# Shifting the order of TensorE's work in a hybrid mixer: paired output moved into the next head's query projection

## What was changed

`paired_out` of a head moves from the end of its rg projection to a place after the fifth matmul of the next head's q projection; for the last head it stands at the end of rg. The turned rows and most sums of columns stand one to ten dense matmuls later than before, and the decayed products are closer together. The last `decayed_out` calls come three matmuls into k. Only TensorE's order changes: no other engine's program is touched.

```diff
                 else:
-                    dense(q, 0, 3)
+                    dense(q, 0, 5)
+                    paired_out(i - 1)
+                    dense(q, 5, 13)
                     column_sums(NORM_D[i - 1])
-                    dense(q, 3, 6)
+                    dense(q, 13, 15)
                     decayed_scores(i - 1, 0)
-                    dense(q, 6, 9)
+                    dense(q, 15, 17)
                     decayed_scores(i - 1, 1)
-                    dense(q, 9, 12)
+                    dense(q, 17, 20)
                     spread(NORM_D[i - 1])
-                    dense(q, 12, 15)
+                    dense(q, 20, 22)
                     decayed_scores(i - 1, 2)
-                    dense(q, 15, 17)
+                    dense(q, 22, 23)
                     decayed_out(i - 1, 0)
-                    dense(q, 17, 19)
+                    dense(q, 23, 24)
                     decayed_scores(i - 1, 3)
                     decayed_out(i - 1, 1)
-                    dense(q, 19, 24)
+                    dense(k, 0, 3)
                     decayed_out(i - 1, 2)
                     decayed_out(i - 1, 3)
-                    dense(k, 0, 4)
+                    dense(k, 3, 6)
                     column_sums(NORM_Q[i], halves)
-                    dense(k, 4, 10)
+                    dense(k, 6, 11)
                     spread(NORM_Q[i], 2)
-                    dense(k, 10, 15)
+                    dense(k, 11, 17)
                     column_sums(NORM_R[i - 1])
-                    dense(k, 15, 21)
+                    dense(k, 17, 23)
                     spread(NORM_R[i - 1])
-                    dense(k, 21, 24)
-                dense(rq, 0, 5)
+                    dense(k, 23, 24)
+                dense(rq, 0, 6)
                 column_sums(NORM_K[i], halves)
-                dense(rq, 5, 11)
+                dense(rq, 6, 12)
                 spread(NORM_K[i], 2)
-                dense(rq, 11, 17)
+                dense(rq, 12, 18)
                 paired_scores(i, 0)
-                dense(rq, 17, 24)
+                dense(rq, 18, 24)
                 paired_scores(i, 1)
                 dense(rk, 0, 8)
                 paired_scores(i, 2)
-                dense(rk, 8, 11)
+                dense(rk, 8, 14)
                 turn_row(i, 0)
-                dense(rk, 11, 19)
+                dense(rk, 14, 20)
                 paired_scores(i, 3)
-                dense(rk, 19, 22)
+                dense(rk, 20, 24)
                 turn_row(i, 1)
-                dense(rk, 22, 24)
-                dense(rg, 0, 8)
+                dense(rg, 0, 10)
                 turn_row(i, 2)
-                dense(rg, 8, 18)
+                dense(rg, 10, 21)
                 turn_row(i, 3)
-                dense(rg, 18, 23)
-                paired_out(i)
-                dense(rg, 23, 24)
+                dense(rg, 21, 24)
+                if i == HEADS - 1:
+                    paired_out(i)
```

## The program it belongs to

```python
def diff_attention(q, k, v, lam):
    # blocks of 128 queries
    def block(args):
        ...
        sc = jnp.einsum('bqhmd,bkhmd->bhmqk', q_blk, k).astype(jnp.float32) * scale
        sc = sc - slopes[None, :, None, None, None] * dist
        sc = jnp.where(dist >= 0, sc, NEG_BIG)
        p = jax.nn.softmax(sc, axis=-1)
        a = p[:, :, 0] - lam * p[:, :, 1]
        return jnp.einsum('bhqk,bkhe->bqhe', a.astype(v.dtype), v)
    ...

def hybrid_mixer(h, w_in, ret_norm, diff_q_norm, diff_k_norm,
                 lambda_q1, lambda_k1, lambda_q2, lambda_k2, diff_norm, w_out, lam_init):
    proj = h @ w_in
    ...
    rq, rk, rv, rg, dq, dk, dvv = jnp.split(proj, cuts, axis=-1)
    ro = retention(rq.reshape(shp_r), rk.reshape(shp_r), rv.reshape(shp_r))
    ro = group_norm(ro, ret_norm).reshape(b, s, RET_WIDTH).astype(h.dtype)
    ro = jax.nn.silu(rg) * ro
    dq = rms_norm(dq.reshape(shp_d), diff_q_norm)
    dk = rms_norm(dk.reshape(shp_d), diff_k_norm)
    ...
    do = diff_attention(dq, dk, dvv, lam)
    do = (rms_norm(do, diff_norm) * (1.0 - lam_init)).reshape(b, s, DIFF_WIDTH).astype(h.dtype)
    return jnp.concatenate([ro, do], axis=-1) @ w_out
```

## Baseline

| | before |
|---|---|
| median of 3 runs | 2475.71 us (2474.52 to 2475.83) |
| profiled execution, its own time | 2475.27 us |
| span of the profile | 2473.4 us |
| TensorE busy | 2365.0 us (96%) |
| ScalarE busy | 872.2 us (35%) |
| VectorE busy | 875.4 us (35%) |
| GpSimd busy | 1016.5 us (41%) |
| share of the chain that ended last: TensorE, VectorE, ScalarE | 88%, 5%, 4% |
| mean granted TensorE clock | 0.971 |

### Profiler output for the unedited kernel

One profiled execution on the slowest core, in us unless ns is written; L12 is line 12 of the kernel. 1 busy time (PEld: TensorE's weight loads), 2 busy tenths in 40 slices (PEclk: granted clock), 3 DMA queues, 4 the chain that ended last, 5 costly groups with the idle time before them and its releaser, 6 DMA issues.

```text
span 2473.4 us, 28358 instructions
## 1 busy us (share of the span) xinstructions
PE 2365.0 (96%) x10724; PEld 1854.0 (75%) x10724; DVE 875.4 (35%) x1473; ACT 872.2 (35%) x1551; POOL 1016.5 (41%) x502
## 2 busy tenths in 40 slices
PE   7999999999899999999999999999999998999997
PEld 6878887876676688788877655567778877788886
DVE  3343425033323223434131466744531122333411
ACT  4222335144424432223322345634542233222332
POOL 3434457722252354344442522142344443444444
PEclk9999999999899999999998999999999997999999
DMA  4323234322121123232340211021123231332232
GB/s 161 102 85 94 94 95 146 116 69 64 56 69 43 60 93 102 85 95 94 95 151 34 67 37 31 22 60 60 47 83 96 89 95 50 95 101 93 85 95 93
DMA packets 76444, 204.12 MB, mean 83 GB/s; under 512 B 7232, under 2 KB 26176, under 8 KB 75968
## 3 DMA queue, kind: packets, MB, share of 16 engines
q1 hardware_dynamic: 72832, 191.92, 24.8%
q10 hardware_dynamic: 3520, 10.97, 1.2%
HBM read 199.71 MB, written 2.10 MB: 82 GB/s over the span
## 4 chain that ended last, share of the span: by engine, by line
PE 88%; DVE 5%; ACT 4%; issue 1%; POOL 1%; DMA 0%; ACTq 0%; DVEq 0%; POOLq 0%
PE bank L712 15%; PE bank L713 15%; PE bank L719 15%; PE bank L984 5%; PE bank L1205 3%; PE bank L1813 3%; PE bank L1814 3%; PE bank L1818 3%; PE bank L1480 3%; PE bank L1616 2%; PE bank L1542 2%; PE bank L1569 2%; PE bank L1551 1%; PE bank L1496 1%; PE bank L1630 1%
## 5 line engine op out<-in xcount | busy, mean ns | idle before, releaser
L542 POOL TENSOR_TENSOR parts<-slot,parts 128x1024 fp32r<-128x1024 f32 (+3 forms) x322 | 703.0, 2183 | 922.3 <-ACT parts L1894 918.9
L712 PE MATMUL bank<-hhi,parts 128*128 128x512 f32 x1440 | 565.5, 393 | 13.4 <-DVE ex L2683 8.5
L713 PE MATMUL bank<-hhi,parts 128*128 128x512 f32 x1440 | 564.0, 392 | 0.0
L1894 ACT ACTIVATE parts<-slot 128x1024 fp32r<-128x1024 f32 (+2 forms) x284 | 275.0, 969 | 797.3 <-PE bank L719 731.3
L719 PE MATMUL bank<-hlo,parts 128*128 128x512 f32 x1440 | 357.3, 390 | 0.0
L712 PEld LDWEIGHTS bank<-hhi,parts 128*128 128x128 f32 x1440 | 272.6, 189 | 75.9 <-issue 15.2
L713 PEld LDWEIGHTS bank<-hhi,parts 128*128 128x128 f32 x1440 | 272.7, 189 | 56.3
L719 PEld LDWEIGHTS bank<-hlo,parts 128*128 128x128 f32 x1440 | 270.5, 188 | 56.1
L536 POOL TENSOR_TENSOR parts<-slot,lanes 128x1024 fp32r<-128x1024 f32 x44 | 87.1, 1980 | 314.9 <-PE bank L1480 151.8
L2685 DVE TENSOR_TENSOR silu<-silu,rinv 128x512 f32<-128x512 f32 x66 | 149.0, 2258 | 60.4 <-ACT silu L1939 60.4
L2683 DVE TENSOR_TENSOR ex<-bank,rinv 128x512 f32<-128x512 f32 x66 | 45.6, 692 | 287.2 <-PE bank L719 266.5
(11 more groups left out here) (485 smaller groups left out, 3796.6 us busy)
## 6 DMA issues: line engine op xcount, KB each, us to landing
slot<-w SPq DMA_DIRECT2D x264, 512.0 KB, 3.5
slot<-w SPq DMA_DIRECT2D x88, 256.0 KB, 2.7
slot<-w SPq DMA_DIRECT2D x48, 448.0 KB, 3.2
hid<-w SPq DMA_DIRECT2D x8, 512.0 KB, 3.5
x<-xT ACTq DMA_DIRECT2D x4, 512.0 KB, 9.6
hid<-headtab ACTq DMA_DIRECT2D x8, 256.0 KB, 4.0
big<-cmpw ACTq DMA_DIRECT2D x1, 2048.0 KB, 8.9
hid<-w SPq DMA_DIRECT2D x8, 256.0 KB, 2.5
```

Source lines behind the costliest of these rows:

```text
L542: pool.tensor_tensor(low, w, high.bitcast(F32), ALU.subtract).then_inc(splits, 1)
L712: pe.matmul(out, high[:, k, :], mhi[:, k, :], start=(start and k == 0), stop=False)
L713: pe.matmul(out, low[:, k, :], mhi[:, k, :], start=False, stop=False)
L1894: act.activation(parts[nth % 2][:, 0, 0:kt, :], slot[j][:, 0:kt, :], ACT.Copy).then_inc(highs, 1)
```

## Expected

TensorE was taken to bound the mixer, so only waits and the clock could move: 4.3 + 1.8 + 1.0 us from waits, 0.5 us lost, 1 us for the clock gave 6.6 us as summed there; forecast 2468 us, range 2461 to 2473.

## Measured

The edit hardly moved the run time (-0.4%).

| | before | changed |
|---|---|---|
| median on the first chip | 2473.78 us of 6 runs (2471.68 to 2475.83) | 2463.49 us of 6 runs (2461.07 to 2467.52) |
| profiled execution, its own time | 2475.27 us | 2461.33 us |
| span of the profile | 2473.4 us | 2459.5 us |
| TensorE busy | 2365.0 us | 2357.6 us |
| mean granted clock | 0.971 | 0.976 |

The ratio is 0.996, with a 95% interval of 0.9947 to 0.9973: about 10 us faster. The two profiled executions lie further apart, 13.9 us, than the medians; 2.5 us of that arose before the changed code begins (the first spread of the mixer starts at 494.26 us before and at 491.76 after; in the first 100 us of the span the granted clock was 0.95 and 0.98).

A forecast was written before the change was run, and what follows sets the result against it.

The forecast's parts named there:

- The sums for the paired norm: Paired norm's sums, heads 0 to 2: with eight dense matmuls behind the paired output the wait goes, 3 x 1.43 = 4.3 us.
- the first turned row: First turned row, four heads: three more matmuls behind rq's end, about 0.65 us against 0.44; 4 x 0.44 = 1.8 us go.
- What held the sums: Sums for the paired norm: 1.43 us wait, as ScalarE squares only after paired output and the copies of the gate's bank.
- the eight matmuls behind the paired output: Ahead of the paired norm's sums: eight dense matmuls, 1.7 us or more, remove the 1.43 us wait in three heads.
- The fourth turned row: Three more matmuls, but ScalarE's copies delayed some 0.4 us: about 0.35 of 0.72 us go, three times, 1.0 us.
- The clock: Granted clock 0.92 in a stretch beginning with a 1.43 us wait; two earlier such waits had no fall: only 1 us counted.
- The last head: Paired output stays close behind the last head's turned row, three matmuls between instead of five: 0.5 us lost.
- The strongest way to slower: Tighter weave makes ScalarE's norms late; clock falls in one or two more heads, some 3 us each, near 2482 us.

## Afterwards

### Why the prediction was right, and where its sum was short

The prediction was 2468 us, 7.7 us below the median then known (2475.71), mostly from waits that later turned rows and sums would remove. Measured was a gain of about 10 us (2463.49 against 2473.78 us in the runs taken together, ratio 0.996, 0.9947 to 0.9973; on another chip 0.9944, 0.993 to 0.9959). The direction and the range held, and so did the mechanism in the main: waits of TensorE went away. Two terms of the sum were too small and one too large, and two of its reasons were not the ones that the runs show.

**The main cause: TensorE's waits in the mixer's four heads went away.** The sums for the paired norm had waited 1.43 us in three heads, the first turned row 0.44 us in four, the fourth 0.72 us in three. In the changed kernel the first two kinds are gone and the third is 0.31 us; TensorE's waits ahead of turned rows and sums are 4.5 us in all, against 11.8. With the sums and what follows them later, and the paired output and turned rows at their old places, the kernel was already at 0.9966 of the time before (0.9952 to 0.998), about 8 us faster. Putting only the turned rows back in the changed kernel cost 4.2 us in the median.

**What held the sums was read rightly; why the wait would go was not.** The prediction said that ScalarE squares only behind its work on the gate's bank. The runs bear this out: with the sums only four matmuls behind the paired output, as before, but rg finished ahead of it, the wait was absent and the time that of the changed kernel (0.9943, 0.9929 to 0.9957). But the prediction credited the eight matmuls behind the paired output, 1.7 us or more, against a wait of 1.43 us. Four matmuls stood there already, and the wait came on top of them; four more are worth about 0.9 us, so distance alone would have left some 0.5 us by this estimate. What let the whole wait go is rg's end ahead of the paired output. A much later place is another cure: with the paired output back inside rg and fourteen matmuls between it and the sums, no wait was left either. In the changed kernel, where both act, rg's end ahead of the paired output was enough by itself.

**The fourth turned row: the size was right by luck.** The prediction took about 0.35 us of 0.72 off, because the row gets three more matmuls (0.65 us) and the second row would delay ScalarE's copies by 0.4 us. The wait fell by 0.41 us, but the delay isn't there: from the start of the last paired scores to the first of ScalarE's exponentials on them it was 4.18 us before and 4.21 changed. The change also moves these scores one matmul later, so that only two of the three matmuls count.

**A removed wait was worth more than its idle time: this term was mis-sized.** The prediction took off 1.43 us for each wait of the sums. From head to head the kernel with later sums took 46.07 us against 47.65, so 1.58 us; the turned rows gave 1.04 us more (45.03), where the waits count 0.85 (0.45, and 0.71 less 0.31). That is 0.1 to 0.15 us more at each wait than its idle time; three heads together gain 7.9 us and not 6.8. No run was made for these tenths, but the rows show a part of them. The sums and the matmuls behind them, before with the wait and changed without it:

```profile
573.97 1.05 PE L996 MATMUL bank<-consts,silu 128*128 128x1 f32 x8 [1.42 <-ACT silu L2123]
574.89 0.94 PE L984 MATMUL bank<-hhi,parts 128*128 128x512 f32 x3
```

```profile
613.45 0.95 PE L996 MATMUL bank<-consts,silu 128*128 128x1 f32 x8
614.26 0.71 PE L984 MATMUL bank<-hhi,parts 128*128 128x512 f32 x2
```

Behind the wait the next matmuls start 0.92 us after the sums, without it 0.81.

**The clock: the step that was most short.** The prediction counted 1 us, since two earlier waits of the same length had no fall behind them. In the kernel before, the granted clock went to 0.50 behind the fourth head's 1.43 us wait in both of its profiles, and cost 3.3 and 1.6 us there (14.81 and 13.17 us for a stretch of 11.55). With only that one wait put back into a kernel without it, the fall came back and cost 1.6 us. In five profiles without the wait the clock stayed at 1.00 there. So the wait is what the fall hangs on in this place; but four equal waits in the second and third heads of the two profiles had none, and why the fourth head is different stays open. Waits in the earlier heads are not needed for it: with the one wait alone it came too. A second fall comes behind the 2.9 to 3.1 us wait at the end of the fourth head, which every kernel has. It was in all three profiles with the 1.43 us wait and in two of the five without; its cost there, against executions without it, was 1.6 to 2.7 us. It was in the first profile of the changed kernel and not in its second, whose mixer was 1.5 us shorter (170.58 us against 172.08 from the first spread to the first matmul of the output projection). What decides about it stays open.

**The last head: the loss was put too high.** The prediction took 0.5 us off for the paired output close behind the turned row of the last head. No wait is listed ahead of it; only the last sums' wait grew, from 0.45 to 0.69 us.

**The sum, for the profiled pairs.** From the first spread of the mixer to the first matmul of the output projection it is 183.66 us before and 172.08 after, 11.6 us less: 4.7 us from the sums (3 x 1.58), 3.1 us from the turned rows of three heads (3 x 1.04), 3.3 us from the clock, and 0.5 us that is left, about the first turned row of the fourth head (0.45 us). For the second profiles of the two kernels it is 183.03 and 170.58 us, 12.5 us less: the same waits, 1.6 us for the fall behind the 1.43 us wait, and 2.6 us for the second fall, which only the kernel before had there. Both are more than the 10.3 us of the medians. Behind the mixer, where the kernels are the same, the four profiles took 1795.5 and 1792.8 us before and 1795.7 and 1801.3 changed; between 1200 and 1800 us of the span the granted clock was 0.97 in the first three and 0.95 in the last. Whether the part behind the mixer gives back some of the gain as a rule, or by chance in these executions, stays open.

**The strongest way to slower didn't come.** The decayed products were moved closer by five matmuls, and none of them waits in the changed kernel.

### What to carry to other kernels

When an engine with a fixed order feeds a busy TensorE, look at what stands in that engine's order ahead of the instruction that releases the wait, and when each of those could start: finishing the accumulation that it copies first may free it, without any more matmuls in between. When a forecast adds distance, count only the matmuls that are new between the two, against the wait as it stands. Count a short wait in a busy stretch at more than its idle time, 0.1 to 0.15 us more here, and look at the clock in slices of a few microseconds behind each wait: the fall behind the 1.43 us wait cost about as much as the wait, or twice as much. Two changes that each look like the cure can both be enough; only putting one back at a time tells what is needed.

### What the runs showed of the hardware that was not expected

A wait that the change left alone, 3.11 us before and 2.88 after, ahead of the third turned row of the last head, stands behind VectorE instructions that took longer beside GpSimd. VectorE and then GpSimd in the kernel before:

```profile
661.30 1.98 DVE L2835 TENSOR_SCALAR ex<-ex,lanes 128x384 f32<-128x384 f32 x1
663.32 2.58 DVE L2839 SCALAR_TENSOR_TENSOR o_sb<-ex,lanes 128x384 f32<-128x384 f32 x1
```

```profile
661.17 1.89 POOL L536 TENSOR_TENSOR parts<-slot,lanes 128x1024 fp32r<-128x1024 f32 x1 [5.77 <-PE bank L984]
663.14 2.34 POOL L542 TENSOR_TENSOR parts<-slot,parts 128x1024 fp32r<-128x1024 f32 x1
```

Together the two took 3.5 us more than the same two VectorE instructions in the third head, enough for the whole wait; those took 0.41 and 0.62 us, where GpSimd began 0.3 us after they were over. Here each started within 0.2 us after a GpSimd instruction and ended 0.2 to 0.4 us after it: 661.30 + 1.98 = 663.28 against 663.06, and 665.90 against 665.48. The page "SBUF — State Buffer" of the Trainium skill, in "SBUF: two separate sides", says that VectorE and GpSimd share a pair of ports that the one which starts first holds for its whole instruction; on VectorE's side this is for operations in a two-port mode or with two inputs in SBUF. By that rule each of the two waits for GpSimd's instruction to end. The trace agrees in that both ended behind it, though each about 0.2 us sooner after GpSimd's end (0.22 and 0.42 us) than its own undisturbed 0.41 and 0.62 us. The changed kernel has the same there: a VectorE instruction on 128x2 took 1.75 us instead of 0.17, and the first of the two above 2.39 us instead of 0.41. No run took GpSimd's work away from this place, so that the two hold each other is read from the times and not tried.

The granted clock fell from 1.00 to 0.50 behind a wait of only 1.43 us on a TensorE that had been busy 44.87 of the 47 us before.
